# The end of a one-layer decoder step: square root table, three extra products, order of the closing tiles

### What is the reference?

```python
D_MODEL = 1024; N_EXPERTS = 32; TOP_EXPERTS = 4; EPS = 1e-6

def rms_norm(x, g):
    y = x * rsqrt(mean(x * x, axis=-1) + EPS)
    return y * g

def moe_ffn(h, ...):                  # for every expert e of a token, with its gate:
    gu = xe @ w_gu[e] + b_gu[e]
    act = (up + 1.0) * gate * sigmoid(SWIGLU_ALPHA * gate)
    y += slot_gate * (act @ w_down[e] + b_down[e])

xp = xp + moe_ffn(rms_norm(xp, g_ffn[l]), ...)
xs = xs + moe_ffn(rms_norm(xs, g_ffn[l]), ...)
y_prompt = rms_norm(xp, g_final)[:, N_META:]
y_sample = rms_norm(xs, g_final)
```

### What was edited?

ScalarE's square root of a constant (`warm`), which stood in the last expert ahead of its scaled rows, stands behind the branch, ahead of the first square. TensorE computes three products of constants (`ones` with `cst`, 128x512, into bank 5, read by nobody) behind the branch and ahead of the waits for the closing product. The five closing tiles are worked through in the order 0, 1, 4, 2, 3 on all engines, so that the tile of 8 rows is the third and a tile of 128 rows is the last.

```diff
+FIN_ORDER = (0, 1, 4, 2, 3)
...
-            for t in range(NTILE):
-                sp.wait_ge(S["fin_y"], t + 1)
+            for m, t in enumerate(FIN_ORDER):
+                sp.wait_ge(S["fin_y"], m + 1)
                 sp.dma_start(o_y[t * P:t * P + TROWS[t]], yf[t][0:TROWS[t]]).then_inc(S["out_done"], 16)
...
                     if last and u == 1:
-                        act.activation(warm, eps_t, ACT.Sqrt)
                         act.wait_ge(S["wide_done"], ne + 1)
...
-            for t in range(NTILE):
+            act.activation(warm, eps_t, ACT.Sqrt)
+            for n, t in enumerate(FIN_ORDER):
                 r = TROWS[t]
-                act.wait_ge(S["fin_gb"], t + 1)
+                act.wait_ge(S["fin_gb"], n + 1)
                 act.activation(junk[0:r], yf[t][0:r], ACT.Square, accum_out=rms2[0:r, t:t + 1]).then_inc(S["fin_sq"], 1)
-                act.wait_ge(S["fin_sq"], t + 1)
+                act.wait_ge(S["fin_sq"], n + 1)
                 act.activation(rms2[0:r, t:t + 1], rms2[0:r, t:t + 1], ACT.Sqrt, bias=eps_t[0:r], scale=1.0 / D).then_inc(S["fin_rs"], 1)
...
+            for _ in range(3):
+                pe.matmul(bank(5), ones[:, :], cst[:, 0:512], start=True, stop=True)
             pe.wait_ge(S["bd_in"], 16)
             pe.wait_ge(S["gT_done"], 1)
             pe.wait_ge(S["back_ready"], 1)
             pe.wait_ge(S["y_ready"], NE + 1)
             pe.wait_ge(S["y_rest"], 1)
-            for t in range(NTILE):
-                if t == 4:
+            for n, t in enumerate(FIN_ORDER):
+                if n == 4:
                     pe.wait_ge(S["fin_gb"], 1)
                 for a in range(2):
-                    mm = pe.matmul(GB[t % 4][0:TROWS[t], a, :], back[:, t, 0:TROWS[t]], y_last[:, 512 * a:512 * a + 512], start=True, stop=True)
+                    mm = pe.matmul(GB[n % 4][0:TROWS[t], a, :], back[:, t, 0:TROWS[t]], y_last[:, 512 * a:512 * a + 512], start=True, stop=True)
                 mm.then_inc(S["gb_ready"], 1)
...
-            def fin_row(t):
+            def fin_row(m):
+                t = FIN_ORDER[m]
...
-            for t in range(NTILE):
+            for m, t in enumerate(FIN_ORDER):
                 r = TROWS[t]
                 dve.wait_ge(yf_full[t], 16)
-                dve.wait_ge(S["gb_ready"], t + 1)
+                dve.wait_ge(S["gb_ready"], m + 1)
                 y2 = yf[t][0:r].rearrange("p (a b) -> p a b", a=2)
-                dve.tensor_tensor(y2, GB[t % 4][0:r], y2, ALU.add).then_inc(S["fin_gb"], 1)
-                if t:
-                    fin_row(t - 1)
+                dve.tensor_tensor(y2, GB[m % 4][0:r], y2, ALU.add).then_inc(S["fin_gb"], 1)
+                if m:
+                    fin_row(m - 1)
             fin_row(NTILE - 1)
```

More of the change, by code:

```diff
@@ L1762, in _ @@
                         experts(b)
-            def fin_row(t):
+            def fin_row(m):
+                t = FIN_ORDER[m]
                 r = TROWS[t]
-                dve.wait_ge(S["fin_rs"], t + 1)
+                dve.wait_ge(S["fin_rs"], m + 1)
                 L(dve.reciprocal(rms2[0:r, t:t + 1], rms2[0:r, t:t + 1]))
```

### What did one profiled run look like?

The page is one execution under the profiler, slowest core; times in us unless marked ns, Lnnn a source line. Parts: engine busy times, 40 slices in busy tenths (PEclk is TensorE's granted clock), DMA queues, the critical chain, the costliest instruction groups (busy, mean ns, idle before and its releaser), DMA issues.

```text
span 1595.5 us, 32865 instructions
## 1 busy us (share of the span) xinstructions
PE 1538.9 (96%) x13183; PEld 710.6 (45%) x13183; DVE 771.4 (48%) x2023; ACT 278.6 (17%) x553; POOL 202.9 (13%) x269
## 2 busy tenths in 40 slices
PE   9999999999999899999999999999999999999996
PEld 7677487787745333333333333333333333333332
DVE  4359638605523553445444453445344544445344
ACT  2310020006211111111211121111111121112113
POOL 3634310015100000000000000000000000000000
PEclk9999999999999799999999999999999999999998
DMA  7455755723262599999999999999999999999992
GB/s 242 156 173 182 257 168 186 251 60 120 93 289 76 199 410 410 401 400 410 411 404 401 402 409 406 403 395 410 408 398 400 406 407 403 405 401 412 406 389 109
DMA packets 70669, 505.26 MB, mean 317 GB/s; under 512 B 12530, under 2 KB 12978, under 8 KB 45387
## 3 DMA queue, kind: packets, MB, share of 16 engines
q1 hardware_dynamic: 60338, 484.79, 76.3%
q0 software_dynamic: 10272, 19.72, 5.0%
HBM read 491.08 MB, written 21.98 MB: 322 GB/s over the span
## 4 chain that ended last, share of the span: by engine, by line
PE 63%; DMA 32%; DVE 1%; issue 1%; ACT 1%; POOL 1%; SPq 0%; DVEq 0%; POOLq 0%; ACTq 0%
PE PS L1278 32%; DMA weight_ring<-w_gu 31%; PE PS L893 16%; PE PS L1202 3%; PE PS L944 2%; PE PS L1009 2%; PE PS L995 1%; PE PS L1059 1%; PE PS L958 1%; POOL weight_ring L601 1%; PE PS L1235 1%; PE PS L1104 0%; PE PS L1284 0%; DMA region_x<-xT 0%; PE PS L1126 0%
## 5 line engine op out<-in xcount | busy, mean ns | idle before, releaser
L1278 PE MATMUL PS<-weight_ring,region_experts 128*32 128x512 f32 x5376 | 599.6, 594 | 26.2 <-DMA weight_ring<-w_gu 25.9
L1278 PEld LDWEIGHTS PS<-weight_ring,region_experts 128*32 128x32 f32 x5376 | 170.2, 110 | 422.6 <-issue 365.9
L1685 DVE TENSOR_TENSOR region_experts<-PS,region_w 128x512 f32<-128x512 f32 x96 | 66.4, 692 | 485.3 <-PE PS L1278 485.3
L1284 PE MATMUL PS<-weight_ring,act_turned 128*32 128x512 f32 x2048 | 225.6, 592 | 0.0
L893 PE MATMUL PS<-region_x,region_w 128*128 128x260 f32 (+1 forms) x928 | 209.4, 385 | 1.0 <-DVE region_x L1495 1.0
L893 PEld LDWEIGHTS PS<-region_x,region_w 128*128 128x128 f32 x928 | 175.4, 190 | 32.9 <-issue 4.6
L1676 DVE STREAM_TRANSPOSE region_experts<-region_x 32x256 f32<-32x256 f32 x372 | 161.4, 434 | 4.7
L824 ACT ACTIVATE region_experts<-region_experts 128x256 f32<-128x256 f32 x96 | 40.0, 417 | 636.6 <-DVE region_experts L1687 636.6
L1284 PEld LDWEIGHTS PS<-weight_ring,act_turned 128*32 128x32 f32 x2048 | 66.7, 110 | 153.0 <-issue 153.0
L653 POOL DMA_INDIRECT y_acc<-region_x,idx_y x31 | 44.9, 1448 | 680.0 <-ACT region_x L844 658.0
L1290 PE MATMUL PS<-weight_ring,act_turned 128*32 128x256 f32 x2048 | 116.4, 379 | 0.0
(11 more groups left out here) (269 smaller groups left out, 1093.9 us busy)
## 6 DMA issues: line engine op xcount, KB each, us to landing
weight_ring<-w_gu SPq DMA_DIRECT2D x112, 2048.0 KB, 13.2
weight_ring<-w_down SPq DMA_DIRECT2D x64, 2048.0 KB, 14.8
ring_more<-w_gu SPq DMA_DIRECT2D x16, 2048.0 KB, 23.0
region_w<-w_mt SPq DMA_DIRECT2D x33, 512.0 KB, 4.3
weight_ring<-cache_kT SPq DMA_DIRECT2D x64, 256.0 KB, 4.2
weight_ring<-cache_v SPq DMA_DIRECT2D x64, 256.0 KB, 4.0
weight_ring<-w_out SPq DMA_DIRECT2D x2, 2048.0 KB, 10.1
weight_ring<-bias_strip SPq DMA_DIRECT2D x1, 2560.0 KB, 12.1
```

Source lines behind the costliest of these rows:

```text
L1278: mm = pe.matmul(bank(g)[GRP * q:GRP * q + GRP], hTe[u][:, k, GRP * g:GRP * g + GRP], weights(k // 2, u)[:, k % 2, SEG * q:SEG * q + SEG], ...
L1284: mm = pe.matmul(bank(3)[GRP * j:GRP * j + GRP], actT[:, kk, GRP * g:GRP * g + GRP], w_dn[:, kk, 512 * h:512 * h + 512], start=(kk == 0), ...
L1685: dve.tensor_tensor(gu, bank(g), b_wide, ALU.add).then_inc(S["biased"], 1)
```

### How fast was the old version?

| what | us |
|---|---|
| median of three runs | 1596.66 |
| the profiled execution, its own time | 1597.36 |
| its span | 1595.5 |
| TensorE busy | 1538.9 (96%) |
| VectorE busy | 771.4 (48%) |
| ScalarE busy | 278.6 (17%) |
| last product of the experts ends | 1572.4 |
| scaled rows of the last expert end (ScalarE L833, VectorE L1735) | 1573.40, 1573.45 |
| closing add of one tile (VectorE L1775) | 1.21 to 1.22 |
| square of one tile (ScalarE L868), its sum read out | 1.06 + 0.19 |
| scaling of one tile (VectorE L1768) | 1.28 |
| last scaling ends | 1593.29 |
| stores of the tiles | 4 of 512 KB, 1 of 32 KB |

### What happened to the run time?

The kernel needs nearly the same time, 0.18% more.

The changed kernel takes 1599.14 us (median of 20 runs) against 1596.16 us of the kernel before (20 runs). The ratio is 1.0018, with a 95% interval of 1.0010 to 1.0026: slower, by 0.18% or 2.9 us (1.6 to 4.2), and so inside the 0.2% that counts as the same here, though the interval reaches beyond it. The profiled execution has a span of 1599.4 us.

The account below looks back on a forecast made before the run. TensorE and weight transfers bound the kernel to about 1572 us, unchanged; then a serial tail does. First reciprocal +1.5 us (table load saving included) and last store +1.1 sum to +2.6: 1599.2 us, range 1595.2 to 1600.4.

Parts of the forecast that it names:

- The products cannot use the idle time: TensorE behind the last expert: sequencer passes the branch until about 1574.8 us; tile 0's product ends at 1581.0 instead of 1578.5.
- The table load: ScalarE, between first square and its root: the load of 1.28 us leaves the path when the root's table is loaded earlier.
- Delay and saving together: Tail up to VectorE's first reciprocal: it moves from 1582.64 to 1584.1 us, +1.5, the saved table load included.
- The last store: End of the kernel: 512 KB instead of 32 KB, 1.3 us instead of about 0.2, so +1.1 us.
- The clock: TensorE behind the gap: products start at the lower clock, 0.53 granted; full clock returns before the last two records.
- The strongest way to a faster kernel: TensorE's gap: branch passed by 1572.7 us, products fill it at full clock; first reciprocal -2.2, store +1.1, time 1595.5 us.
- the two ways: TensorE's gap: products start behind it at about 1574.8 us, total 1599.2 us, or fill it at full clock, total 1595.5 us.

### Why was the prediction right?

The main cause of the measured slowdown is the three products of constants, put behind TensorE's branch. They delay the first closing product by 2.65 us in the profiled executions, and that they cost the time was shown both ways: put alone into the kernel before they make it 0.14% slower (1599.52 against 1596.82 us, ratio 1.0005 to 1.0023), and taken out of the changed kernel they leave no slowdown (1596.08 against 1596.82 us, ratio 0.9985 to 1.0004).

**The products cannot use the idle time.** The prediction said that TensorE's gap of 2.4 us is not a wait for the scaled rows, which ends after 1 us, but the sequencer's way past the branch, so that work placed behind the branch starts only when the gap is over. That was right. The gap (from the end of the last product of the experts to TensorE's next record) is 2.0 to 2.4 us in all six profiled executions that have the branch directly behind the last expert, whatever comes next: the products, which wait for no result, started no earlier (after 2.44 and 2.00 us) than the closing product, which does. With TensorE's branch and its body left out, the products started at once and the add of the first closing tile came at 4.60 us behind the last product of the experts, against 8.80 in the changed kernel. The products themselves ran for 4.54 us, mostly at the lower clock, but in the kernel before that slow stretch had fallen on the closing product; what they add is their six records as at full clock, 6 x 0.43 = 2.6. Against the changed kernel without the products the add came 4.5 to 4.6 us later (8.80 against 4.20 and 4.33), because there the slow stretch was missing in both executions; why it was missing is open.

The instruction data fits: 16 KB move about 0.5 us ahead of the gap, and they are gone with the branch and its body. Passing a body that is not entered is a jump over it. The Trainium skill, page "Runtime: NRT & Kernel Launch", section "Instruction fetch mechanics", says that "a taken branch whose target isn't in the current 2-page window forces a DMA fetch of the target page before execution can continue". The trace agrees with it so far as a fetch comes first and the next record 2.5 to 2.9 us behind it; the piece itself moves within 0.15 us. That the fetch, and no other part of the branch, takes the time was not tried. Nor does every branch cost this: ScalarE passes a branch on the same condition, with a shorter body, between its last scaled rows and its table load, and there is 0.02 us between the two (in the changed kernel 1575.09 and 1575.11 us); how much of it ran beside those rows, 0.94 us of work, the trace does not show.

**The table load.** The prediction took the load of 1.28 us off the path, less the part in which the add of the second tile then ends last. Right: from the first add to the first reciprocal it is 4.05 us in both executions of the kernel before and 4.04 with the products alone, and 2.85 to 2.86 us in all five executions of kernels that have the root moved: 1.19 us saved. No run moved the root alone; the saving is read from these traces. The Trainium skill, page "ScalarE activation tables: per-element evaluation and per-set limits", section "Table sets in the compiler and the runtime", says that the table loads are placed "per block". This agrees with the trace: before, the load at 1563.63 us for the root ahead of the branch did not spare the later ones at 1573.42 (ahead of the first square) and 1581.02 (ahead of the first root); with the root first behind the branch, one load at 1575.11 served all the squares and roots.

Delay and saving together: the first reciprocal was forecast 1.5 us later and came 1.46 us later (11.66 against 10.20 us behind the last product of the experts).

**The last store.** Forecast +1.1 us for 512 KB instead of 32 KB. The mechanism was right and the size a little off: from the last scaling to the end it is 2.2 to 2.3 us in the three executions with the tile of 8 rows last and 3.0 to 3.1 us in the five with a tile of 128 rows last, so +0.8. The 512 KB moved within 1.3 us, as forecast, but the 32 KB needed 0.4 us, where the prediction had put about 0.2, a figure that none of its rows shows. No run changed the order of the tiles alone.

**The clock.** The prediction had the products start at the lower clock. They started at full clock, and the lower one (0.50 granted, 1.2 GHz) came 0.9 us later, for 3.4 us. The sum does not change, since in the two executions compared the stretch at the lower clock lay wholly ahead of the end of the first closing product and cost the same 1.7 us. Hidden in this was a risk that the prediction did not name: gap and clock differ from one execution to another. In a second execution of the kernel before the first closing product came 0.7 us earlier, 0.3 by a shorter gap and 0.4 because part of the slow stretch fell behind it. The tails (from the last product of the experts to the end of the span) thus differ by 2.3 to 3.0 us between before and after, and the measured times by 2.9 (1.6 to 4.2).

**How near the number was.** Forecast were 1599.2 us, measured 1599.14. To agree so closely was in part luck: the forecast started from 1596.66 us, the median of three runs, where 20 runs gave 1596.16, the store was 0.3 us too dear, and the measured difference is itself uncertain by 1.3 us either way. What stands is the sum of about +2.3 to +3.0 us and the reason for it.

**The strongest way to a faster kernel.** It needed the branch passed at once, and forecast -2.2 us for the first reciprocal and 1595.5 us. With the branch gone the first reciprocal came 2.7 us earlier than before (7.46 against 10.20), and the kernel took 1595.44 us against 1596.82. By the ratio of 0.9997 (0.9988 to 1.0005) a gain is not shown, though one of the forecast size is not ruled out. So the direction on the tail was right, and what decided between the two ways was the reading of a gap that no engine's result explained.

### What carries over to other kernels?

Before idle time is filled, see what ends it. If the results an engine waits for are there and the gap goes on, as here, look for a branch that the engine's own sequencer has to pass. Here work placed behind that branch started only when the gap was over, and work placed ahead of it in program order filled the gap: with the same three products ahead of the branch the add of the first closing tile came at 4.79 us behind the last expert, instead of 8.80 us. That these products then win anything over none at all is not shown (0.9993 of the time before with them, 0.9994 without).

Here an activation that was to bring a table in ahead of time did so only in the same straight piece of program as its users, behind the branch (1.19 us saved); and a small last store ended the kernel sooner than a large one, by 0.8 us.

### What did the runs show of the hardware?

A branch that was passed and not entered cost TensorE 2.0 to 2.4 us of standing still, in six executions of four kernels. Its body holds a whole pass of the experts; whether a shorter one costs less was not tried on TensorE, but ScalarE passed its own shorter one with 0.02 us between two instructions. Records handed out ahead of the branch hid it: with six more of them, 2.6 us of work, the closing product followed 0.2 us later than without a branch. They just sufficed, since the first weight load behind the branch still came 2.7 us behind the piece of 16 KB of instruction data.

The gap was followed by a stretch of about 3.4 us at the lower of TensorE's clocks in four of the six executions, beginning 0.15 to 1.1 us behind the restart (before 0.15 and 0.6, after 0.9, before with the products alone 1.1), and by none in the two of the changed kernel without the products, whose gaps were 2.1 and 2.3 us. Where there was no gap, there was no such stretch. The Trainium skill, page "TensorE: Matmul & The Clock Gate", section "Part 1: The HAM clock gate", calls the number of matmuls at the lower clock at a kernel's start "run-variable". Here, late in the kernel, it was the place of the stretch that differed between two executions of one kernel, and not its length.
